# One decoder layer on one core: the part with additions on TensorE starts one tile earlier, and the third front carries 288 rows in place of 396

## The chip, the cores and the metric

The kernel runs on one core of a Trainium2 chip. The time is device time in microseconds (us) of one execution. Three executions of the kernel before are given, and one more that the hardware profiler recorded; all durations here are from that one.

## What is computed

One layer of a decoder for 1024 prompt tokens and 8 sequences of 8 new tokens, in fp32. The tokens are handled in 9 tiles of 128 (the last tile holds the 64 new tokens twice). Cut to what matters here:

```python
h = x @ w_in                       # u, v, q, k, v, memory q, 3 gates
a = spatial_gate(u, v)             # chunks of 128, and softmax attention into 256 memory tokens
b = stick_breaking(q, k, v)        # causal over the prompt; the new tokens over 2048 cached positions
x = LN1(alpha*x + ((sum of sigmoid(gate) * branch @ w_br) @ w_out))
# PEER, for each token t:
s1, s2 = top16(q1 . keys1), top16(q2 . keys2)       # 8 heads
idx, g = top16 of the 256 sums, softmax of them     # 128 experts per token
hid = (u_tab[idx] . x)                              # 128 dot products of 1024
y   = sum over k of g*gelu(hid[k]) * v_tab[idx[k]]
x = LN2(alpha*x + y)
```

## The kernel before

The 9 tiles go through the layer in three groups of 2, 3 and 4 tiles (`GROUPS`, L2161). The work on a group up to LN1 and the scores of the keys is its **front**. A front has stages that follow one another with a meeting of SyncE, TensorE, ScalarE and VectorE (`Gate`) between them: `project` (x @ w_in), `local` (spatial gate and memory attention), `prompt` (stick-breaking attention of prompt tiles), for the last group also `sample` (the new tokens over the paged cache), `sum` (gates and branches), `mix` (w_out and LN1) and `route` (queries and key scores of PEER). At the end of a front SyncE raises `tile_ready` by the group's tiles (L2275).

The PEER part (`Peer`, L1606) is written in **rows**: a tile has 128, four to a unit. A row is the gather, for all 128 tokens, of one expert: 8 KB for each token, of which the first half is from `u_tab` and the second from `v_tab`, so 1.05 MB. GpSimd issues it as an indirect DMA (L1698 in the fronts, L2025 behind them). VectorE makes the dot product with x1 (L1887, or L2117 behind the fronts), ScalarE the gelu for four rows, VectorE the coefficient (L1893) and then adds the scaled second half to y (L1903). The next tile's experts are picked between the rows of a tile (`TopK`, L1459): searches for the largest values, at 18 steps spread over the tile (`EARLY_PARTS`), or over its last quarter (`LATE_PARTS`) where the scores of the next tile come from a front that has not ended.

Two programs work on rows. Beside the second and third front, each stage calls `Background.vector` and `Background.scalar` (L142) at fixed places of its VectorE and ScalarE programs, and these put in as many rows as the stage's share in the table, divided over the places, up to a limit. There GpSimd has 8 row buffers, and a gather waits for the addition of the row 8 before it. Behind the third front `Peer.rest` (L1981) does what is left: it has 16 row buffers (8 more in the memory that the fronts no longer use), and TensorE makes the additions there, as products of a row with a diagonal matrix of the coefficients (L2066), two of 512 columns for each row, while VectorE only makes dot products and picks.

`late` and `tail` say where the change from one to the other lies. `late` is the tiles that stand last beside a front, tiles 1 and 4; `tail` is the first tile of the part with additions on TensorE, tile 5. The third front has the limit

```python
Background(peer, group["shares"], ((starts[g] - 1) * UNITS + LATE) * ROWS)   # g = 2: (4 * 32 + 24) * 4 = 608
```

so it carries the rows from 224 to 608 (the shares make 396, of which the last 12 find nothing to do), and `rest` first finishes rows 608 to 640 with additions on VectorE (`self.vector(v, per_tile, first * per_tile)`, L2146) and then does tiles 5 to 8, 448 rows (tile 8 has half as many).

Of the kernel before, what the change touches and what calls it, by code (L numbers as in the profile page):

```python
# [32 lines left out]
TT = PT + 1  # L33
# [18 lines left out]
ROWS = 4  # L52
# [11 lines left out]
class Steps:  # L64
# [3 lines left out]
    def __init__(self, sem, names, credit=1):  # L68
        self.sem, self.names, self.credit = sem, names, credit
        self.index = {n: i for i, n in enumerate(names)}  # L70
        assert len(self.index) == len(names)
        self.last = -1
# [1533 lines left out]
class Peer:  # L1606
# [12 lines left out]

    HALVES = ((slice(0, NEW), slice(0, TKN // 2)), (slice(NEW, P), slice(TKN // 2, TKN)))  # L1620

    def __init__(self, sem, dr, ph, n_tiles, late):
        self.dr, self.n_tiles, self.late, self.tail = dr, n_tiles, late, max(late) + 1
        self.lng = ph.sb("lng", [P, D])
        self.lnb = ph.sb("lnb", [P, D])
        self.iota = ph.sb("iota", [P, TOPK])
# [56 lines left out]
    def gather(self, block):  # L1683
# [49 lines left out]
        @block.gpsimd  # L1733
        def _(pool):
            for dst, src in ((self.lng[:], "ln2_g"), (self.lnb[:], "ln2_b"), (self.iota[:], "iota")):
                pool.dma_start(dst, dr[src]).then_inc(self.const_loaded, 16)
            load_score(pool, 0)

            n = 0
            for stop in sorted({0, *self.late}):  # L1740
                if stop - n > 1:
                    with pool.Fori(n, stop) as i:
                        tile(pool, i)
                elif stop - n == 1:
                    tile(pool, n)
                tile(pool, stop, late=stop in self.late)
                n = stop + 1
            assert n == self.tail
# [232 lines left out]
    def rest(self, block, sem, ph):  # L1981
# [28 lines left out]
        def _(pool):  # L2010
            def block_of_rows(n, i, half, first_block):
# [4 lines left out]
                for s in range(self.STAGE):  # L2016
# [10 lines left out]
                        in_offset=bass.IndirectOffsetOnAxis(ap=staged[half][:, s:s + 1], axis=0)  # L2027
                    ).then_inc(row_loaded[at % self.RING], 16)

            for n, units in tiles:  # L2030
                pool.wait_ge(self.picked, self.KSTEP * n + self.KSTEP)
                if n == last:
# [128 lines left out]
GROUPS = (  # L2161
    dict(tiles=2, shares=None),
    dict(tiles=3, shares=dict(project=69, local=27, prompt=42, sum=56, mix=18, route=31)),
    dict(tiles=4, shares=dict(project=83, local=32, prompt=44, sample=82, sum=82, mix=25, route=48)),
)
assert sum(g["tiles"] for g in GROUPS) == TT
MIX_PARTS_AHEAD = (4, 3, 1)
# [2 lines left out]
def build(nc, dr):  # L2170

    with nc.semaphore("unwaited") as unwaited:
# [68 lines left out]
        with ph.ctx, ExitStack() as own:  # L2241
            starts = [sum(x["tiles"] for x in GROUPS[:g]) for g in range(len(GROUPS) + 1)]
            with nc.Block() as block:

                peer = Peer(sem_of(own, "peer", lasting), dr, ph, TT, late=[s - 1 for s in starts[1:-1]])
                peer.gather(block)
                gate = Gate(sem_of(own, "gate", lasting)("passed"))

# [13 lines left out]

                for g, group in enumerate(GROUPS):
                    bg = NoBackground() if g == 0 else \
                        Background(peer, group["shares"], ((starts[g] - 1) * UNITS + LATE) * ROWS)
                    with ExitStack() as front_own:
                        made = []
                        coming = front(block, made, gate, front_own, bg, g, starts[g], group["tiles"], coming,
# [117 lines left out]
```

## Time and profile before

| | us |
|---|---|
| median of 3 executions | 4763.74 (4762.78 to 4778.71) |
| the profiled execution, its own time | 4760.8 |
| its span, first to last instruction | 4759.1 |
| VectorE busy | 3156.8 (66%) |
| TensorE matmul busy | 3287.7 (69%) |
| GpSimd busy | 1371.5 (29%) |
| ScalarE busy | 993.8 (21%) |

The span is 1.7 us shorter than the execution's time. A share of busy time is a mean over all stages; the three fronts and the part behind them have different limits, so the stages are to be read one by one. In the rows below PE is TensorE, DVE VectorE, ACT ScalarE, POOL GpSimd and SP SyncE; a letter q behind it is its queue of instructions.

### The profile page before, as it was taken

The numbers are of one execution on the slowest core, as the hardware profiler recorded it, in microseconds if no ns is written. First come the engines' busy times: TensorE is split into PE (matmuls) and PEld (weight loads), VectorE is DVE, ScalarE is ACT, GpSimd is POOL, SyncE is SP. The second block draws the span as 40 slices with busy tenths as digits, with TensorE's granted clock in tenths as the row PEclk, the third lists the DMA queues.
The fourth block names the chain that finished last, engine by engine and source line by source line (L and its number), as shares of the span: only waits on it lengthen the run. The fifth ranks groups of instructions, "written<-read, shape, count | busy, mean of one in ns | idle before, by whom it ended". The sixth has DMA issues, their size and how long they took to land. (4 is left out here: it accounts for less than half of the span.)

```text
span 4759.1 us, 38038 instructions
## 1 busy us (share of the span) xinstructions
PE 3287.7 (69%) x10576; PEld 1746.7 (37%) x10576; DVE 3156.8 (66%) x6031; ACT 993.8 (21%) x2018; POOL 1371.5 (29%) x1287
## 2 busy tenths in 40 slices
PE   8679975446978885456445547986805777777776
PEld 7467642334535332344211213433402333333332
DVE  0121377996777887899566566778596666766754
ACT  0120101343211011255223222221101111111111
POOL 0000033322223343322111112333234454444432
PEclk9789987567999997577577668998958899889989
DMA  5344489778999999756999998999869999999988
GB/s 210 112 150 177 166 351 368 279 261 304 367 373 368 349 388 386 289 192 219 349 398 410 406 401 303 380 370 357 321 238 402 421 421 421 421 421 421 421 356 336
DMA packets 312620, 1579.68 MB, mean 332 GB/s; under 512 B 36631, under 2 KB 96203, under 8 KB 155918
## 3 DMA queue, kind: packets, MB, share of 16 engines
q0 software_dynamic: 158288, 1151.42, 61.1%
q1 hardware_dynamic: 123614, 377.41, 20.8%
q10 hardware_dynamic: 30560, 49.03, 2.8%
q8 instruction: 64, 1.05, 0.1%
q14 instruction: 94, 0.77, 0.0%
HBM read 1526.49 MB, written 50.99 MB: 331 GB/s over the span
## 5 line engine op out<-in xcount | busy, mean ns | idle before, releaser
L1698 POOL DMA_INDIRECT peer_row<-in_peer_uv,peer_staged x640 | 775.7, 1212 | 2054.0 <-DVE peer_y L1903 1957.3
L1887 DVE SCALAR_TENSOR_TENSOR peer_row<-peer_row,peer_x 128x1024 f32<-128x1024 f32 x640 | 779.5, 1218 | 180.1 <-DMA peer_row<-in_peer_uv,peer_staged 149.7
L1903 DVE SCALAR_TENSOR_TENSOR peer_y<-peer_row,peer_coef,peer_y 128x1024 f32<-128x1024 f32 x640 | 817.2, 1277 | 0.0
L2066 PE MATMUL tail_y<-peer_row,tail_diag 128*128 128x512 f32 x896 | 442.8, 652 | 312.0 <-ACT tail_diag L2079 312.0
L2066 PE MATMUL tail_y<-tail_row,tail_diag 128*128 128x512 f32 x896 | 430.9, 638 | 128.4 <-ACT tail_diag L2079 128.4
L264 PE MATMUL pr_b<-pr_xT,pr_w 128*128 128x256 f32 (+2 forms) x1152 | 393.1, 505 | 89.4 <-ACT pr_st L305 39.8
L888 PE MATMUL gs_gp<-gs_xT,gs_w 128*128 128x256 f32 (+2 forms) x1152 | 393.1, 495 | 30.6 <-DMA gs_w<-in_w_gate 18.5
L2066 PEld LDWEIGHTS tail_y<-peer_row,tail_diag 128*128 128x128 f32 x896 | 182.1, 209 | 571.9 <-issue 386.0
L2025 POOL DMA_INDIRECT peer_row<-in_peer_uv,tail_staged x224 | 253.5, 1132 | 311.8 <-PE tail_y L2066 247.0
L2025 POOL DMA_INDIRECT tail_row<-in_peer_uv,tail_staged x224 | 257.3, 1149 | 278.1 <-PE tail_y L2066 238.7
L264 PEld LDWEIGHTS pr_b<-pr_xT,pr_w 128*128 128x128 f32 x1152 | 226.8, 198 | 254.3 <-issue 141.9
L2066 PEld LDWEIGHTS tail_y<-tail_row,tail_diag 128*128 128x128 f32 x896 | 178.7, 204 | 379.9 <-issue 211.2
L888 PEld LDWEIGHTS gs_gp<-gs_xT,gs_w 128*128 128x128 f32 x1152 | 223.2, 194 | 189.1 <-issue 123.6
L898 PE MATMUL gs_bp<-gs_brT,gs_w 128*128 128x256 f32 (+2 forms) x768 | 264.7, 493 | 25.8 <-DMA gs_brT<-scratch_mT 19.7
L1116 PE MATMUL rt_b<-mg_zT,rt_w 128*128 128x256 f32 (+2 forms) x768 | 254.4, 495 | 11.8 <-DVEq L100 6.5
L1787 ACT ACTIVATE peer_coef<-peer_hid 128x4 f32<-128x4 f32 x160 | 32.8, 205 | 1023.7 <-DVE peer_row L1887 1022.7
L2117 DVE SCALAR_TENSOR_TENSOR peer_row<-peer_row,peer_x 128x1024 f32<-128x1024 f32 x128 | 156.4, 1223 | 113.7 <-DMA peer_row<-in_peer_uv,tail_staged 106.3
L2117 DVE SCALAR_TENSOR_TENSOR tail_row<-tail_row,peer_x 128x1024 f32<-128x1024 f32 x128 | 156.5, 1223 | 103.5 <-DMA tail_row<-in_peer_uv,tail_staged 103.3
L653 PE MATMUL at_aTp<-at_ident,at_soft 128*128 128x128 f32 x288 | 70.1, 368 | 203.8 <-ACT at_soft L736 203.8
L1332 PE MATMUL sa_z<-sa_kc,sa_qpad 128*32 128x512 f32 x512 | 104.7, 962 | 141.3 <-DMA sa_kc<-in_cache_k 141.1
L264 PE MATMUL pr_b<-pr_w,pr_xT 128*128 128x512 f32 x432 | 192.8, 608 | 10.7 <-ACT pr_st L305 10.7
L2079 ACT ACTIVATE tail_diag<-tail_ident,peer_coef 128x128 f32<-128x128 f32 x448 | 143.1, 390 | 265.6 <-DVE peer_coef L1893 265.6
(216 smaller groups left out, 4304.2 us busy)
## 6 DMA issues: line engine op xcount, KB each, us to landing
sa_kc<-in_cache_k SPq DMA_DIRECT2D x128, 512.0 KB, 15.3
sa_vc<-in_cache_v SPq DMA_DIRECT2D x128, 512.0 KB, 14.0
pr_w<-in_w_in SPq DMA_DIRECT2D x27, 2048.0 KB, 10.8
gs_w<-in_w_gate SPq DMA_DIRECT2D x36, 1024.0 KB, 9.6
rt_w<-in_w_q SPq DMA_DIRECT2D x24, 1024.0 KB, 9.6
gs_w<-in_w_br SPq DMA_DIRECT2D x24, 512.0 KB, 4.8
gs_w<-in_w_br SPq DMA_DIRECT2D x12, 1024.0 KB, 8.3
mx_w<-in_w_out SPq DMA_DIRECT2D x12, 1024.0 KB, 9.9
```

The costliest lines, as they stand in the source:

```text
L264: last = pe.matmul(out, lhsT(k), rhs(k), start=k == 0, stop=k == KD - 1)
L888: last = pe.matmul(gate_ps[j % 2][:, 0:n], wbuf[ug % 3][:, k, mf * P:(mf + 1) * P], xT[:, k, c0:c0 + n], start=k == 0, stop=k == KD - 1)
L898: last = pe.matmul(branch_ps[j % 2][:, 0:n], wbuf[ub % 3][:, k, mf * P:(mf + 1) * P], brT[:, KOFF[b] + k, c0:c0 + n], start=k == 0, stop=k ...
L1116: last = pe.matmul(bank[j % 4][:, 0:n], wbuf[u % 3][:, k, b * P:(b + 1) * P], xT[:, k, c0:c0 + n], start=k == 0, stop=k == KD - 1)
L1332: last = pe.matmul(z[s][W * j:W * (j + 1), :], qpad[:, j, hh, :], kc[s][:, :, h * P:(h + 1) * P], start=hh == 0, stop=hh == HH - 1)
L1698: pool.indirect_dma_start(out=self.row[b][:], out_offset=None, in_=dr["peer_uv"], in_offset=bass.IndirectOffsetOnAxis(ap=self.staged[slot] ...
L1887: v.scalar_tensor_tensor(out=self.row[b][:, 0:D], in0=self.row[b][:, 0:D], scalar=1.0, in1=self.x1[:], op0=ALU.mult, op1=ALU.mult, accum_o ...
L1903: v.scalar_tensor_tensor(out=self.y[:], in0=self.row[b][:, D:2 * D], scalar=self.coef[:, col:col + 1], in1=self.y[:], op0=ALU.mult, op1=AL ...
L2025: pool.indirect_dma_start(out=row[at % self.RING][:], out_offset=None, in_=dr["peer_uv"], in_offset=bass.IndirectOffsetOnAxis(ap=staged[ha ...
L2066: done = pe.matmul(part[:], diag[r % (2 * ROWS)][:], row[place(j, k)][:, D + hf * 512:D + (hf + 1) * 512], start=j == 0 and k == 0, stop=j ...
L2079: act.activation(diag[r % (2 * ROWS)][:], ident[:], ACT.Copy, scale=self.coef[:, ROWS * j + k:ROWS * j + k + 1]).then_inc(diaged, 1)
L2117: v.scalar_tensor_tensor(out=u, in0=u, scalar=1.0, in1=self.x1_of(n)[:], op0=ALU.mult, op1=ALU.mult, accum_out=self.hid[:, col:col + 1]).t ...
```

## The change

Tile 4 is no longer a late tile. The part with additions on TensorE begins with it (`tail` 5 becomes 4), the third front ends at row 512, and its shares are a new row of the table. GpSimd waits for all nine tiles to be ready before it begins the last part, since its 8 further buffers lie in the fronts' memory.

```diff
-    def __init__(self, sem, dr, ph, n_tiles, late):
-        self.dr, self.n_tiles, self.late, self.tail = dr, n_tiles, late, max(late) + 1
+    def __init__(self, sem, dr, ph, n_tiles, late, tail):
+        self.dr, self.n_tiles, self.late, self.tail = dr, n_tiles, late, tail
...
-            for stop in sorted({0, *self.late}):
+            for stop in sorted({0, *self.late, self.tail - 1}):
...
+            pool.wait_ge(self.tile_ready, self.n_tiles)
             for n, units in tiles:
...
-    dict(tiles=4, shares=dict(project=83, local=32, prompt=44, sample=82, sum=82, mix=25, route=48)),
+    dict(tiles=4, shares=dict(project=72, local=14, prompt=10, sample=90, sum=72, mix=10, route=20)),
...
-                peer = Peer(sem_of(own, "peer", lasting), dr, ph, TT, late=[s - 1 for s in starts[1:-1]])
+                peer = Peer(sem_of(own, "peer", lasting), dr, ph, TT, late=[starts[1] - 1], tail=starts[2] - 1)
...
-                        Background(peer, group["shares"], ((starts[g] - 1) * UNITS + LATE) * ROWS)
+                        Background(peer, group["shares"], ((starts[1] - 1) * UNITS + LATE if g == 1 else peer.tail * UNITS) * ROWS)
```

The second front stays as it is: its limit is 224 rows in both. The new limit of the third is 4 * 32 * 4 = 512, and 224 + 288 = 512.

GpSimd where the last part begins, before. `L1698` is a gather of the part before it, `L2034` the copy of the picked indices of the tile, `L2038` the load of the next tile's scores.

```order
L1698 DMA peer_row<-in_peer_uv,peer_staged 128x2048 [waits peer_added]
L1730 REGISTER_ALU
L1730 COMPARE_AND_BRANCH
L2009 UNCONDITIONAL_BRANCH
L2034 COPY peer_index<-peer_index_next 128x128 [waits peer_picked]
L2038 DMA peer_score<-scratch_scores 128x2048 [waits peer_tile_ready,peer_indexed]
L2013 COPY tail_staged<-peer_index 128x32
L2025 DMA peer_row<-in_peer_uv,tail_staged 128x2048 [waits g1_local_act_steps,peer_added]
L2025 DMA peer_row<-in_peer_uv,tail_staged 128x2048 [waits peer_added] x7
L2025 DMA tail_row<-in_peer_uv,tail_staged 128x2048 x8
```

The same place in the change (lines behind it are one higher).

```order
L2009 UNCONDITIONAL_BRANCH
L2035 COPY peer_index<-peer_index_next 128x128 [waits peer_picked,peer_tile_ready]
L2039 DMA peer_score<-scratch_scores 128x2048 [waits peer_tile_ready,peer_indexed]
L2013 COPY tail_staged<-peer_index 128x32
L2025 DMA peer_row<-in_peer_uv,tail_staged 128x2048 [waits g1_local_act_steps,peer_added]
L2025 DMA peer_row<-in_peer_uv,tail_staged 128x2048 [waits peer_added] x7
L2025 DMA tail_row<-in_peer_uv,tail_staged 128x2048 x8
```

The copy of the indices, and with it every gather of the last part, now waits for `tile_ready` too, and the part holds five tiles instead of four.

VectorE near the end of the third front's `prompt` stage, before: `L683`, `L706`, `L711` and `L692` are the four operations on a piece of attention, `L1887` and `L1903` a row.

```order
L683 TENSOR_SCALAR at_positive<-at_z,at_bias 128x512
L706 SCALAR_TENSOR_TENSOR at_sums<-at_positive,at_sums,at_soft 128x512
L711 SCALAR_TENSOR_TENSOR at_soft<-at_z,at_bias,at_sums 128x512
L692 SCALAR_TENSOR_TENSOR at_soft<-at_positive,at_z 128x512
L1887 SCALAR_TENSOR_TENSOR peer_row,peer_hid<-peer_row,peer_x 128x1024
L1903 SCALAR_TENSOR_TENSOR peer_y<-peer_row,peer_coef,peer_y 128x1024
L683 TENSOR_SCALAR at_positive<-at_z,at_bias 128x512
L706 SCALAR_TENSOR_TENSOR at_sums<-at_positive,at_soft 128x384
L711 SCALAR_TENSOR_TENSOR at_soft<-at_z,at_bias,at_sums 128x384
L692 SCALAR_TENSOR_TENSOR at_soft<-at_positive,at_z 128x512
L1887 SCALAR_TENSOR_TENSOR peer_row,peer_hid<-peer_row,peer_x 128x1024
L1903 SCALAR_TENSOR_TENSOR peer_y<-peer_row,peer_coef,peer_y 128x1024
```

And in the change.

```order
L683 TENSOR_SCALAR at_positive<-at_z,at_bias 128x512
L706 SCALAR_TENSOR_TENSOR at_sums<-at_positive,at_soft 128x384
L711 SCALAR_TENSOR_TENSOR at_soft<-at_z,at_bias,at_sums 128x384
L692 SCALAR_TENSOR_TENSOR at_soft<-at_positive,at_z 128x512
L683 TENSOR_SCALAR at_positive<-at_z,at_bias 128x512
L706 SCALAR_TENSOR_TENSOR at_sums<-at_positive,at_sums,at_soft 128x512
L711 SCALAR_TENSOR_TENSOR at_soft<-at_z,at_bias,at_sums 128x512
L692 SCALAR_TENSOR_TENSOR at_soft<-at_positive,at_z 128x512
```

A row stood behind nearly each of the 48 pieces; now one stands behind each fifth.

## Rows read from the trace of the kernel before

**Rows 1.** Page, sections 1 and 2: busy times; DMA share in 40 slices.

```profile
PE 3287.7 (69%) x10576; PEld 1746.7 (37%) x10576; DVE 3156.8 (66%) x6031; ACT 993.8 (21%) x2018; POOL 1371.5 (29%) x1287
...
DMA  5344489778999999756999998999869999999988
```

**Rows 2.** Windows of the third front's seven stages, and two behind it; last columns PEclk, DMA, GB/s.

```profile
1550.90:1871.50 320.60, 260.00 (x576) 113.14 (x576) 275.80 (x615) 30.56 (x63) 123.11 (x107) 0.89 0.96 380
1871.50:2015.80 144.30, 61.28 (x192) 46.28 (x192) 115.34 (x202) 32.14 (x65) 44.10 (x41) 0.51 0.87 311
2015.80:2284.30 268.50, 159.47 (x696) 120.82 (x696) 256.43 (x366) 141.23 (x252) 62.78 (x57) 0.73 0.60 205
2284.30:2873.00 588.70, 298.84 (x2056) 105.37 (x2056) 364.06 (x727) 169.70 (x291) 98.66 (x103) 0.67 0.99 393
2873.00:3192.70 319.70, 282.11 (x640) 123.76 (x640) 246.14 (x346) 74.61 (x88) 103.87 (x102) 0.94 0.90 353
3192.70:3303.00 110.30, 67.72 (x160) 30.91 (x160) 84.03 (x121) 16.52 (x27) 30.59 (x31) 0.82 0.90 355
3303.00:3437.10 134.10, 126.51 (x384) 63.64 (x384) 87.41 (x117) 19.04 (x33) 43.12 (x41) 0.98 0.85 339
3437.10:3572.60 135.50, 0.00 (x0) 0.00 (x0) 122.22 (x304) 4.31 (x10) 48.57 (x44) 0.50 0.71 248
3572.60:4759.10 1186.50, 872.79 (x1792) 360.77 (x1792) 755.08 (x1701) 192.80 (x589) 518.33 (x466) 0.90 0.98 404
```

**Rows 3.** Page, section 5: dot product and addition of a row on VectorE.

```profile
L1887 DVE SCALAR_TENSOR_TENSOR peer_row<-peer_row,peer_x 128x1024 f32<-128x1024 f32 x640 | 779.5, 1218 | 180.1 <-DMA peer_row<-in_peer_uv,peer_staged 149.7
L1903 DVE SCALAR_TENSOR_TENSOR peer_y<-peer_row,peer_coef,peer_y 128x1024 f32<-128x1024 f32 x640 | 817.2, 1277 | 0.0
```

**Rows 4.** Windows: one whole tile of the last part, between two index copies.

```profile
3883.20:4211.40 328.20, 249.32 (x512) 103.09 (x512) 217.71 (x508) 54.17 (x167) 150.60 (x135) 0.92 1.01 421
```

**Rows 5.** Timeline of GpSimd and VectorE around the end of the third front.

```profile
3437.67 0.56 POOL L1691 DMA_DIRECT2D peer_score<-scratch_scores  x1 [32.55 <-SPq L2275]
...
3439.35 0.97 POOL L1698 DMA_INDIRECT peer_row<-in_peer_uv,peer_staged  x1 [0.92 <-POOL peer_staged L1709]
...
3446.81 1.23 DVE L1887 SCALAR_TENSOR_TENSOR peer_row<-peer_row,peer_x 128x1024 f32<-128x1024 f32 x1 [4.03 <-DMA peer_row<-in_peer_uv,peer_staged]
...
3572.64 1.09 POOL L2025 DMA_INDIRECT peer_row<-in_peer_uv,tail_staged  x1 [0.83 <-POOL tail_staged L2013]
...
3586.88 1.23 DVE L2117 SCALAR_TENSOR_TENSOR peer_row<-peer_row,peer_x 128x1024 f32<-128x1024 f32 x1 [7.09 <-DMA peer_x<-scratch_x]
```

**Rows 6.** Groups on VectorE between 2004 and 2284 us: the attention's own operations.

```profile
L711 DVE SCALAR_TENSOR_TENSOR at_soft<-at_z,at_bias,at_sums 128x512 f32<-128x512 f32 (+2 forms) x48 | 32.6, 679 | 1.0
L683 DVE TENSOR_SCALAR at_positive<-at_z,at_bias 128x512 f32<-128x512 f32 (+2 forms) x48 | 32.5, 677 | 11.7 <-PE at_z L644 11.0 <-PE at_z L640 0.7
L706 DVE TENSOR_TENSOR_SCAN at_sums<-at_positive,at_sums,at_soft 128x512 f32<-128x512 f32 x24 | 30.6, 1274 | 0.0
L692 DVE SCALAR_TENSOR_TENSOR at_soft<-at_positive,at_z 128x512 f32<-128x512 f32 (+2 forms) x48 | 29.3, 609 | 0.1
L706 DVE TENSOR_TENSOR_SCAN at_sums<-at_positive,at_soft 128x256 f32<-128x256 f32 (+2 forms) x24 | 22.7, 945 | 0.0
```

**Rows 7.** Timeline of TensorE: the last matmuls of `project` in the third front.

```profile
1798.64 44.32 PE L264 MATMUL pr_b<-pr_w,pr_xT 128*128 128x512 f32 x96 [3.46 <-ACT pr_st L305]
```

**Rows 8.** `local`: tiles 1 and 4 of the third group, then a tile of the first.

```profile
1892.69 0.77 PE L450 MATMUL lb_spat<-lb_ws,lb_gv 128*128 128x128 f32 x2 [7.33 <-DVE lb_gv L505]
...
1984.56 0.79 PE L450 MATMUL lb_spat<-lb_ws,lb_gv 128*128 128x128 f32 x2 [10.69 <-DVE lb_gv L505]
...
190.50:212.40 21.90, 12.55 (x49) 9.53 (x49) 6.42 (x12) 6.32 (x13) 0.00 (x0) 0.66 0.09 25
```

**Rows 9.** Chain of waits in `mix` and `route` of the third front.

```profile
3196.07 24.93 DMA mx_lnb<-in_ln_b
...
3303.05 111.73 PE rt_b L1116 x256
```

## The prediction

> **What bounds the kernel now.** I read the page first. No engine is busy over 69% of the span, and the DMA engines are near full in most slices of the second half [rows 1]. So the limit differs by stage, and the windows tell it [rows 2], by their last columns and by whichever engine is close to the length of the window. Behind the first 135 us of the last part the transfers are the limit: a whole tile between two index copies takes 328.2 us with the DMA share at 1.01 and 421 GB/s, while VectorE is busy 217.7 and TensorE 249.3 of it [rows 4]. That is 2.56 us for each of its 128 rows, and 1.05 MB at 421 GB/s is 2.49 us; the rest is the tile's scores, x1 and y. In the third front, `sample` is bound the same way (DMA 0.99, 393 GB/s, VectorE 364 of 589 us), `route` and most of `sum` by TensorE (126.5 of 134.1, 282 of 320), `prompt` by VectorE (256 of 268.5, DMA only 0.60), `project` by VectorE and DMA together (276 of 321, DMA 0.96), and `local` and `mix` by chains that go from engine to engine, into which the rows are put one by one (VectorE 115 of 144 and 84 of 110). The stretch from the front's end to the first gather of the last part, 135.5 us, holds the last 32 rows of tile 4 with all picks of tile 5 between them; VectorE is busy 122 us of it and the DMA share falls to 0.71.
>
> The rule by which I judge the change: 96 rows leave the front, and those with the 32 of the slow stretch are done in the last part. They are worth moving if they cost more where they are than the transfer time that they take behind.
>
> **What the last part costs now.** All of tile 4 is one more tile at the transfer limit: +328.2 us [rows 4]. The slow stretch goes: −135.5 us [rows 2]. The picks of tile 5 are not lost, they move into tile 4's 328 us, where VectorE has 110 us free, as it does for the other tiles. Then the beginning. Now the first gather of the last part starts 2.9 us after its index copy, among rows already under way, and the first dot product stands 14.2 us behind that gather, 7.1 of it a wait for x1 [rows 5]. In the change GpSimd may only begin when the front has ended. The nearest row is the late tile's own restart: score load at 3437.67, gather at 3439.35, its dot product at 3446.81, so 7.5 us for a first row [rows 5]. The index copy and its wait add about 1.2 us to those 1.7. Tile 4's x1 is asked for at the end of tile 3, so I expect no wait for it, but the score load is ahead of the first row (1 MB, 2.5 us). So +2.9 for the start and −4 (10 us in place of 14.2): the other 1186.5 us are unchanged. Sum for what follows the front: 328.2 − 135.5 + 2.9 − 4 = **+191 us**. The ends: +183 if the empty start costs nothing further, +205 if the buffers 4 to 7, which wait for the last four additions of tile 3, keep the transfers idle for 10 us.
>
> The price of 328 us stands on 421 GB/s. The Trainium skill, HBM Reference (Specifications (TRN2)), gives about 358 GB/s as what is effective per core and about 425 for a core that streams alone. This case's trace has the second. By the first figure the tile would be an estimated 386 us and the loss 58 us larger; the measured row decides.
>
> **What the front gives back.** VectorE needs 1.22 + 1.28 us for a row [rows 3], and its picks besides.
>
> `project`, 83 to 72 rows: VectorE is busy 275.8 us with 83 rows, 3.32 each; 11 rows are 36 us. TensorE's last matmul now ends at 1843.0 [rows 7], 28.5 us before the stage does; with fewer rows it also waits less for ScalarE, so it can end earlier too. −34 (ends: −24, if TensorE does not move and 4 us follow it, and −48).
>
> `local`, 32 to 14 rows: from tile 1 to tile 4 of the group TensorE's first product stands 91.9 us apart, 30.6 us a tile with 8 rows each; in the first group, without rows, 21.9 [rows 8]. Three or four rows a tile fit mostly where VectorE waits anyway, so 23 a tile: −30 (−20, if each row costs its share of the 8.7, and −35, if none is left).
>
> `prompt`, 44 to 10 rows: the attention's own VectorE work is 32.6 + 32.5 + 30.6 + 29.3 + 22.7 = 147.7 us [rows 6], and 10 rows with a few picks add 30. TensorE is busy 159 us at a granted clock of 0.73 and becomes the second limit. From 268.5 us with 256 busy I come to about 200: −69 (−50, if the chain from engine to engine then rules at 4.5 us a piece, and −85, close to VectorE's work alone).
>
> `sample`, 82 to 90 rows: 8 rows at 1.05 MB and 393 GB/s are 2.67 us each: +21 (0, if they fit in the 1% that is free and elsewhere, to +26).
>
> `sum`, 82 to 72: TensorE is busy for all but 38 us of it, and the later picks of tile 4, pairs and lookups, now fall here, so that VectorE's work hardly shrinks: −6 (0 to −25, the rows' transfer time).
>
> `mix`, 25 to 10: the stage starts with 24.9 us of waiting for its loads [rows 9], behind that VectorE alternates between rows and LN1. Fifteen rows are 37 us of VectorE; half or more of them stood in the chain, and the loads share the engines with fewer gathers: −22 (−12 to −37).
>
> `route`, 48 (36 done) to 20: 111.7 us of it are one unbroken run of products [rows 9]. −3 (0 to −8).
>
> Sum: −34 − 30 − 69 + 21 − 6 − 22 − 3 = **−143 us** for 96 rows, 1.5 us each, where the last part pays 2.5. Net +48 us on the profiled execution's 4760.8, so 4809; that execution is 2.9 us below the median, which is well inside what the runs show, and I give **4810 us**. The edits of the `Peer` constructor and of the list of stops change only which loop a tile is in, and cost nothing.
>
> **Rivals.**
> (a) The front gives back nearly what VectorE is relieved of. For it: `prompt` and `project` are at 0.95 and 0.86 of VectorE. Then `project` −45, `local` −35, `prompt` −85, `sample` 0, `mix` −35, `sum` −15, `route` −8, in all −223: net −32, 4729 us. Against it: it needs the strong end in nearly each stage. It decides once the 96 rows bring over 2.25 us each. One mechanism would carry much of it: granted clock. TensorE has 0.73 in `prompt` and 0.89 in `project` [rows 2], between the levels of 1.2 and 2.4 GHz; fewer waits there raise it. The Trainium skill, TensorE: Matmul & The Clock Gate (What's actually happening), has the clock follow how busy TensorE was. `sum` and `route`, at 0.94 and 0.98, have nothing to gain by it.
> (b) The two sides nearly cancel: front −165 to −213, of which `prompt` −80 and `mix` −30 are the most. Net −22 to +26, about 4770 us.
> (c) The front gives back little: the stages are chains and the rows stood in their gaps. `prompt` −50, `project` −24, `local` −20, `mix` −12, `sample` +26, no more: −80, and the start of the last part at +205: net +125 at the worst, about 4865. For it: in `prompt` TensorE's low clock and ScalarE's table loads remain. Against: VectorE's 95% there.
> (d) That the change does not do what it says I can exclude, since the order of instructions shows rows and tile moved.
>
> **How the numbers follow.** A difference of 0.5%, 24 us, is about what a measurement of this kernel can tell from no change. My forecast, net +27 to +75, has 0.56; (a) 0.12; (b) 0.19; (c) 0.13. So faster 0.12, same 0.19, slower 0.69. The range holds the forecast, most of (b) and of (c): 4755 to 4855; what lies outside is (a) and the worst of (c). The likeliest case alone is 4788 to 4840.
>
> **What would show it.** In the profile of the changed kernel: the third front should end near 3294 us, with `prompt` about 200 us and `sample` about 610. From there to the end should be 1513 us, at 421 GB/s from its first microseconds, with no stretch below it but the dip before the last tile. VectorE should make 96 + 32 fewer additions of rows (512), TensorE 256 more products of 512 columns. I am wrong on the front if `prompt` is shorter than 185 or longer than 220 us, on the last part if a whole tile 4 takes other than 320 to 330 us, and on the whole if the front gives back more than 190 us.

## The result and the profile after

The changed kernel takes 4823.23 us (median of 4, 4816.65 to 4825.97), the kernel before 4763.26 us beside it (median of 4, 4760.21 to 4778.71): a ratio of 1.0132, 95% interval 1.0115 to 1.015. (Ratios here are the recorded ones with their intervals, and can differ a little from the quotient of the two medians, here 1.0126.) It is slower by about 60 us; forecast were 4810 us and slower. The profiled execution took 4816.65 us, its span is 4814.8.

The page of the change, sections 1, 2 and 5: busy times, the DMA engines' share in 40 slices, dot product and addition of a row in the fronts.

```profile
PE 3496.4 (73%) x11088; PEld 1825.4 (38%) x11088; DVE 3013.4 (63%) x5905; ACT 1008.6 (21%) x2125; POOL 1359.5 (28%) x1259
...
DMA  5344499778999897339999988867999999999988
...
L1887 DVE SCALAR_TENSOR_TENSOR peer_row<-peer_row,peer_x 128x1024 f32<-128x1024 f32 x512 | 623.1, 1217 | 128.2 <-DMA peer_row<-in_peer_uv,peer_staged 105.0
...
L1903 DVE SCALAR_TENSOR_TENSOR peer_y<-peer_row,peer_coef,peer_y 128x1024 f32<-128x1024 f32 x512 | 653.4, 1276 | 0.0
```

VectorE makes 512 additions of rows, 128 fewer than in [rows 3], and TensorE's products rise from 10576 [rows 1] to 11088. These are 512 records more, four for each of the 128 rows, as in [rows 4], where the program has two products for a row. In `prompt`, which lost 34 of its 44 rows, the DMA share was 7, 5 and 6 in slices 17 to 19 [rows 1]; slices 17 and 18 now have a 3.

Windows of the change, the same stages as in [rows 2]: `project`, `local`, `prompt`, `sample`, `sum`, `mix`, `route`, then the 328.3 us behind the front's end, which is the length of a tile in [rows 4] and no event of this trace, and the rest.

```profile
1544.00:1841.70 297.70, 251.99 (x576) 110.78 (x576) 244.68 (x547) 30.61 (x61) 107.11 (x93) 0.92 0.95 370
1841.70:1962.10 120.40, 57.49 (x192) 43.20 (x193) 64.35 (x127) 29.91 (x59) 18.63 (x19) 0.59 0.66 220
1962.10:2146.70 184.60, 126.24 (x696) 96.41 (x696) 162.94 (x225) 116.98 (x226) 12.88 (x13) 0.89 0.31 100
2146.70:2770.50 623.80, 290.79 (x2056) 104.02 (x2056) 389.33 (x715) 174.41 (x296) 112.41 (x114) 0.67 0.98 386
2770.50:3088.80 318.30, 279.40 (x641) 123.06 (x641) 238.49 (x418) 65.09 (x77) 96.88 (x89) 0.94 0.83 323
3088.80:3171.60 82.80, 65.96 (x160) 30.27 (x160) 48.92 (x73) 10.79 (x19) 10.76 (x12) 0.87 0.70 267
3171.60:3306.40 134.80, 127.07 (x384) 63.79 (x384) 48.23 (x68) 21.21 (x32) 19.69 (x21) 0.97 0.57 214
3306.40:3634.70 328.30, 236.57 (x483) 97.93 (x484) 218.23 (x505) 52.68 (x162) 164.86 (x145) 0.88 1.01 416
3634.70:4814.80 1180.10, 897.09 (x1822) 369.80 (x1820) 748.44 (x1696) 194.05 (x593) 515.42 (x458) 0.91 0.98 405
```

Against [rows 2] the third front gives back 124 us: `project` −23, `local` −24, `prompt` −84, `sample` +35, `sum` −1, `mix` −27.5, `route` +1. What follows it is 1508.3 us long instead of 1321.4: +187. That makes +63; the front also began 7 us earlier, at 1544.0 and not 1550.9, through code that the change doesn't touch (it begins between 1544 and 1559 in all profiles of this study), so the two profiled spans differ by 55.7.

GpSimd and VectorE of the change at the start of the last part.

```profile
3306.48 0.29 POOL L2035 COPY peer_index<-peer_index_next 128x128 uint32<-128x128 uint32 x1 [38.03 <-SPq L2276]
...
3308.69 0.97 POOL L2025 DMA_INDIRECT peer_row<-in_peer_uv,tail_staged  x1 [0.84 <-POOL tail_staged L2013]
...
3315.74 1.23 DVE L2118 SCALAR_TENSOR_TENSOR peer_row<-peer_row,peer_x 128x1024 f32<-128x1024 f32 x1 [21.56 <-DMA peer_row<-in_peer_uv,tail_staged]
...
3319.17 1.27 POOL L2025 DMA_INDIRECT peer_row<-in_peer_uv,tail_staged  x1 [5.77 <-DVE peer_y L1903]
...
3643.50 1.22 DVE L2118 SCALAR_TENSOR_TENSOR peer_row<-peer_row,tail_x 128x1024 f32<-128x1024 f32 x1 [3.74 <-DMA peer_row<-in_peer_uv,tail_staged]
```

GpSimd stood 38 us at the end of the front for `tile_ready`. The first gather comes 2.2 us after the gate, its dot product 7 us later, and the fifth gather waits 5.8 us for the last additions of tile 3. The last line is the first dot product of tile 5: it stands 327.8 us behind that of tile 4, so that this is what tile 4 takes.

### The profile page after: what moved, and what is told of

Same layout as the page of the kernel before. It is cut to its first block and busy times, and to the rows that moved or that the text cites. A ratio compares the mean times of both kernels' runs of the same rounds, so it can differ in the third digit from the quotient of the medians.

```text
span 4814.8 us, 38932 instructions
## 1 busy us (share of the span) xinstructions
PE 3496.4 (73%) x11088; PEld 1825.4 (38%) x11088; DVE 3013.4 (63%) x5905; ACT 1008.6 (21%) x2125; POOL 1359.5 (28%) x1259
## 3 DMA queue, kind: packets, MB, share of 16 engines
q8 instruction: 68, 1.11, 0.1%
## 5 line engine op out<-in xcount | busy, mean ns | idle before, releaser
L1698 POOL DMA_INDIRECT peer_row<-in_peer_uv,peer_staged x512 | 612.0, 1195 | 1956.8 <-DVE peer_y L1903 1864.7
L2067 PE MATMUL tail_y<-peer_row,tail_diag 128*128 128x512 f32 x1152 | 571.4, 654 | 215.7 <-ACT tail_diag L2080 215.7
L1887 DVE SCALAR_TENSOR_TENSOR peer_row<-peer_row,peer_x 128x1024 f32<-128x1024 f32 x512 | 623.1, 1217 | 128.2 <-DMA peer_row<-in_peer_uv,peer_staged 105.0
L2067 PE MATMUL tail_y<-tail_row,tail_diag 128*128 128x512 f32 x1152 | 563.3, 647 | 151.2 <-ACT tail_diag L2080 151.2
L1903 DVE SCALAR_TENSOR_TENSOR peer_y<-peer_row,peer_coef,peer_y 128x1024 f32<-128x1024 f32 x512 | 653.4, 1276 | 0.0
L2025 POOL DMA_INDIRECT peer_row<-in_peer_uv,tail_staged x288 | 334.6, 1162 | 392.1 <-PE tail_y L2067 314.1
L2025 POOL DMA_INDIRECT tail_row<-in_peer_uv,tail_staged x288 | 335.1, 1163 | 356.5 <-PE tail_y L2067 302.0
L2067 PEld LDWEIGHTS tail_y<-tail_row,tail_diag 128*128 128x128 f32 x1152 | 233.1, 207 | 480.5 <-issue 277.3
L2118 DVE SCALAR_TENSOR_TENSOR peer_row<-peer_row,peer_x 128x1024 f32<-128x1024 f32 x160 | 195.7, 1224 | 173.7 <-DMA peer_row<-in_peer_uv,tail_staged 173.2
L2118 DVE SCALAR_TENSOR_TENSOR peer_row<-peer_row,tail_x 128x1024 f32<-128x1024 f32 x128 | 156.5, 1224 | 114.2 <-DMA peer_row<-in_peer_uv,tail_staged 113.9
L2118 DVE SCALAR_TENSOR_TENSOR tail_row<-tail_row,tail_x 128x1024 f32<-128x1024 f32 x128 | 156.6, 1223 | 102.7 <-DMA tail_row<-in_peer_uv,tail_staged 102.4
```

What stands on the lines that cost most here:

```text
L1698: pool.indirect_dma_start(out=self.row[b][:], out_offset=None, in_=dr["peer_uv"], in_offset=bass.IndirectOffsetOnAxis(ap=self.staged[slot] ...
L1887: v.scalar_tensor_tensor(out=self.row[b][:, 0:D], in0=self.row[b][:, 0:D], scalar=1.0, in1=self.x1[:], op0=ALU.mult, op1=ALU.mult, accum_o ...
L1903: v.scalar_tensor_tensor(out=self.y[:], in0=self.row[b][:, D:2 * D], scalar=self.coef[:, col:col + 1], in1=self.y[:], op0=ALU.mult, op1=AL ...
L2025: pool.indirect_dma_start(out=row[at % self.RING][:], out_offset=None, in_=dr["peer_uv"], in_offset=bass.IndirectOffsetOnAxis(ap=staged[ha ...
L2067: done = pe.matmul(part[:], diag[r % (2 * ROWS)][:], row[place(j, k)][:, D + hf * 512:D + (hf + 1) * 512], start=j == 0 and k == 0, stop=j ...
L2118: v.scalar_tensor_tensor(out=u, in0=u, scalar=1.0, in1=self.x1_of(n)[:], op0=ALU.mult, op1=ALU.mult, accum_out=self.hid[:, col:col + 1]).t ...
```

## The experiments

The main theory was that of the forecast: the tile costs its transfers, and the front gives back what each stage's limit allows, so that the table decides as much as the tile does. The rival was that the restart of the last part, or its wait, costs what is missing. Each kernel's stage lengths are gate to gate, from its own profile, so each is one execution; those of the runs that carry the argument stand here, and `last` is from the end of the front to the end.

| rows in the seven stages | project | local | prompt | sample | sum | mix | route | last |
|---|---|---|---|---|---|---|---|---|
| before: 83/32/44/82/82/25/36 | 320.6 | 144.4 | 268.5 | 588.7 | 319.9 | 110.1 | 134.6 | 1321.4 |
| change: 72/14/10/90/72/10/20 | 297.6 | 120.4 | 184.6 | 623.9 | 318.2 | 82.8 | 134.9 | 1508.3 |
| before, a second profile | 322.4 | 138.4 | 263.7 | 595.3 | 316.6 | 111.0 | 135.2 | 1319.2 |
| no rows: 0 in all | 265.1 | 100.2 | 151.7 | 438.4 | 294.8 | 70.7 | 139.0 | 2408.6 |
| before scaled: 60/24/32/60/60/18/34 | 269.8 | 123.8 | 235.1 | 539.1 | 308.4 | 104.1 | 141.2 | 1510.4 |
| into `sum`: 72/14/10/47/100/10/35 | 298.9 | 121.0 | 183.8 | 518.2 | 362.0 | 88.3 | 141.3 | 1509.7 |
| by price: 64/24/14/60/80/12/34 | 272.2 | 127.3 | 197.7 | 545.4 | 315.1 | 91.0 | 141.7 | 1510.7 |
| old code by price: 70/26/40/70/100/25/53 | 293.4 | 127.6 | 269.5 | 574.8 | 374.5 | 110.3 | 166.8 | 1320.4 |

The two profiles of the kernel before show how far a stage varies by itself: up to 6.6 us, and 4 us over the whole front. The difference of a few us in one stage, and a price read from it, is no firmer than that.

**The front without rows.** All shares 0; the last part then begins with the rows of the third front, added on VectorE.

```diff
-    dict(tiles=4, shares=dict(project=72, local=14, prompt=10, sample=90, sum=72, mix=10, route=20)),
+    dict(tiles=4, shares=dict(project=0, local=0, prompt=0, sample=0, sum=0, mix=0, route=0)),
...
-                self.vector(v, per_tile, first * per_tile)
+                self.vector(v, 4 * per_tile, first * per_tile)
```

(and the same count for ScalarE).

> The changed kernel with all shares of the third front at 0; all 288 rows are done behind it on VectorE. It gives the length of each stage without rows, so the price of the rows in it. Theory P (a row's price depends on the stage: nothing where TensorE is the limit, transfer time in sample): project 285 us (298 with 72 rows), local 108 (120 with 14), prompt 160 (185 with 10), sample 370 (624 with 90), sum 300 (318 with 72), mix 70 (83 with 10), route 131 (135 with 20). Rival theory U (a row costs its transfer time, 2.5 us, in every stage, since the transfers are the limit of the whole): project 118, local 85, prompt 160, sample 400, sum 138, mix 58, route 85 at the least. Under both the whole is slower than before by several hundred us, as 288 rows stand alone behind the front at 3 to 4 us each.

It took 5429.76 us (one run). `project`, `sum` and `route` stay at 265.1, 294.8 and 139.0 us with no row in them, where the rival theory of one price in all stages had 118, 138 and 85: rows do not cost their transfer time everywhere. The forecast lengths were 20 us too long in `project` and 68 too short in `sample`. Windows of `prompt` and `sample` there:

```profile
1924.67:2076.39 151.72, 114.50 (x696) 85.15 (x696) 137.08 (x192) 107.98 (x217) 0.00 (x0) 0.98 0.17 52
2076.39:2514.83 438.44, 250.13 (x2056) 95.44 (x2056) 136.32 (x274) 107.87 (x225) 0.00 (x0) 0.79 0.88 330
```

The front alone is 1459.9 us. The kernel before puts 384 rows into it for 1886.7 − 1459.9 = 426.8 us, 1.11 us each; the change 288 for 302.5 us. In `prompt` TensorE's busy time falls from 159.5 us to 126.2 to 114.5, and its granted clock rises from 0.73 to 0.89 to 0.98, as the rows leave. TensorE is then busy for 0.59, 0.68 and 0.75 of the stage: the less it waits between the same 696 products, the higher the clock and the less of its time they take. VectorE is busy for 137.1 of the 151.7 us even so, and is what the stage lasts by.

**The shares of the change, the code of before.** Tile 4 is again finished with additions on VectorE and 8 buffers; the third front carries the change's 288 rows. Only the line of shares differs from the kernel before; set against the change it reads:

```diff
-                peer = Peer(sem_of(own, "peer", lasting), dr, ph, TT, late=[starts[1] - 1], tail=starts[2] - 1)
+                peer = Peer(sem_of(own, "peer", lasting), dr, ph, TT, late=[s - 1 for s in starts[1:-1]])
...
-            pool.wait_ge(self.tile_ready, self.n_tiles)
```

(and `tail`, the list of stops and the limit as before).

> The kernel before with only the seven shares of the third front replaced by those of the change (288 rows), so that tile 4 is done behind the front with additions on VectorE and 8 row buffers, and the part with 16 buffers still begins at tile 5. My theory: the third front from its first stage to its end takes 1762 us as in the changed kernel (1886 before), within 8 us; tile 4 then takes 128 rows at 2.5 us of VectorE each, plus 61 us of picks, plus waits for rows that are only one unit ahead, 400 us in place of 328; the whole 4870 to 4920 us. Rival (the restart with empty buffers and the wait for all nine tiles cost the change much): then this kernel, which has no such wait for its gathers, does tile 4 in under 340 us and the whole is at or below the changed kernel's 4823.

It took 4916.81 us (one run). Its last part:

```profile
3328.52:4915.10 1586.58, 881.67 (x1792) 363.94 (x1792) 1116.69 (x2325) 205.82 (x627) 701.63 (x624) 0.80 0.95 385
```

1586.6 us against 1508.3, and `route` 148.2 against 134.9. The whole is in the forecast range; the front is 1777.7 us, 15 longer than the change's, of which 13 are `route` and were not forecast. So the two halves of the change have opposite signs: taking 96 rows out of the front by this table costs 4916.8 − 4760.8 = +156 us, and the rest of the change gives 4816.7 − 4916.8 = −100 us, of which 78 lie in the last part, 13 in `route` and 7 before the third front, where the profiles vary. Tile 4 with its start is far shorter in the changed code, wait and restart included: to the first dot product of tile 5 it takes 337 us there and 415 here. So it isn't this half that made the change slow; the loss is in what the front gave back.

**Another 288 rows: before's table, scaled.**

```diff
-    dict(tiles=4, shares=dict(project=72, local=14, prompt=10, sample=90, sum=72, mix=10, route=20)),
+    dict(tiles=4, shares=dict(project=60, local=24, prompt=32, sample=60, sum=60, mix=18, route=34)),
```

> The changed kernel with the shares of the kernel before scaled to 288 (project 60, local 24, prompt 32, sample 60, sum 60, mix 18, route 34). Theory P: project -5 us, local +10, prompt +54 (22 rows at 2.47 us, as they cost in the change), sample -80 (30 rows), sum -5, mix +13, route 0 against the changed kernel; whole -13, so about 4810 us. If instead the change's own table was the loss and the scaled one is right, the whole is at or below 4764. Theory U: 4823.

4780.76 us (one run), 42 us better than the change's median and 29 better than forecast. Its front is 1721.2 us, the change's 1762.4. `prompt` and `sample` moved as forecast (+50.5 and −84.8 us); the miss is `project`, whose 12 rows fewer brought 28 us and not 5.

**43 rows out of `sample`, into `sum` and `route`.**

```diff
-    dict(tiles=4, shares=dict(project=72, local=14, prompt=10, sample=90, sum=72, mix=10, route=20)),
+    dict(tiles=4, shares=dict(project=72, local=14, prompt=10, sample=47, sum=100, mix=10, route=35)),
```

> The changed kernel with 43 rows moved out of sample: 28 to sum (72 to 100) and 15 to route (20 to 35); 288 rows as before it. Theory P: sample gets shorter by 43 rows of transfer time at 2.67 us, 115 us (up to 190 at the 4.4 us a row by which it grew in the change); sum gets longer by 0 to 30 us, since VectorE there comes to 310 of 318 us; route stays within 3 us. Net -85 to -130, so about 4720 us, below the kernel before. Theory U: what sample gives back, sum and route take, net within 15 us, 4810 to 4835.

4777.76 us (median of 5), ratio 1.0049 to before, 1.0032 to 1.0067. `sample` fell by 105.7 us, 2.5 for each of 43 rows, close to the price of a row's transfer; but the 28 rows into `sum` cost 43.8 and the 15 into `route` 6.4. The forecast of 4720 us had at most 30 and 3 for them, and missed by 58 us.

**A table by price.** From these stages each row's price could be read. From 0 to 60 rows `project` grows by only 4.7 us, then 2.3 us for each row to 72. `local` pays 1.4 each up to 14. `prompt` pays 3.3 each for its first 10, then 2.3 and 2.8. `sample` pays 1.7 each up to 60, and 2.3 to 2.8 behind. `sum` pays about 0.3 each up to 82 and 2.3 behind. `route` takes 134 to 139 us with 0, 20 and 36 rows, but 141 in the changed code with 34 or 35. The small prices are within the spread of a stage.

```diff
-    dict(tiles=4, shares=dict(project=72, local=14, prompt=10, sample=90, sum=72, mix=10, route=20)),
+    dict(tiles=4, shares=dict(project=64, local=24, prompt=14, sample=60, sum=80, mix=12, route=34)),
```

> The changed kernel with its 288 rows put where the stages' lengths with 0, some and many rows showed them cheapest (project 64, local 24, prompt 14, sample 60, sum 80, mix 12, route 34). Theory P, read off those lengths: project 278, local 124, prompt 195, sample 539, sum 320, mix 88, route 141, in all 1685 us against 1762 in the change; the last part unchanged at 1509. So 75 us faster than the change, about 4745 us and 0.3% below the kernel before. Theory M (moving tile 4 behind the front loses by itself, whatever the table): the whole stays over 4790.

4755.42 us (median of 10), ratio 0.9992, 0.9975 to 1.0009: no different from before, where the forecast had 0.3% less, and 68 us below the change, where it had 75. Windows of its `project`, `sample` and `sum`:

```profile
1554.36:1826.53 272.17, 249.83 (x576) 110.62 (x576) 223.21 (x505) 30.52 (x59) 94.77 (x83) 0.96 0.95 374
...
2151.61:2696.99 545.38, 286.03 (x2056) 101.77 (x2056) 298.86 (x520) 151.91 (x272) 71.65 (x77) 0.69 0.98 385
2696.99:3012.04 315.05, 279.42 (x640) 123.24 (x640) 253.88 (x486) 73.18 (x86) 102.69 (x99) 0.94 0.91 350
```

The front is 72.0 us shorter than the change's with the same 288 rows: `sample` −78.5 and `project` −25.4, against +13.1 in `prompt` and +18.8 in `local`, `mix`, `sum` and `route` together. Now the 96 rows that left before's front bring 1886.7 − 1690.4 = 196.3 us, 2.04 each, and the last part is 189.3 us longer. So the change's slowness is its table: with the same code and another table the loss is gone. The tile's move is neither gain nor loss as far as these tables show it.

**Is the old code just as improvable?** The same prices for 384 rows in the kernel before.

```diff
-    dict(tiles=4, shares=dict(project=83, local=32, prompt=44, sample=82, sum=82, mix=25, route=48)),
+    dict(tiles=4, shares=dict(project=70, local=26, prompt=40, sample=70, sum=100, mix=25, route=53)),
```

> The kernel before, tile 4 late and the last part beginning at tile 5, with its 384 rows put by the same prices (project 70, local 26, prompt 40, sample 70, sum 100, mix 25, route 53). Theory P: project -28, local -14, prompt -11, sample -27, sum +42, route +6 us: 32 us faster than before, about 4723 to 4731. If the table before was already at its best, the run is within 10 us of the kernel before or slower.

4786.22 us (median of 6), ratio 1.0054, 1.0035 to 1.0073: slower, where 32 us less were forecast. `sum` and `route` there:

```profile
2814.56:3189.01 374.45, 294.41 (x641) 126.19 (x641) 304.22 (x474) 88.63 (x103) 137.13 (x125) 0.90 0.90 352
...
3299.30:3466.07 166.77, 131.77 (x384) 68.26 (x384) 129.66 (x172) 20.72 (x39) 66.79 (x62) 0.89 0.96 380
```

`sum` grew by 54.6 us for 18 rows, 3 each, although no engine is full (VectorE 304 of 374 us, DMA 0.90), and `route` by 32.2 for 17. The forecast had 42 and 6 us for the two. The prices hold only inside the range in which they were read. This table doesn't improve the old code; one table doesn't show that before's is its best.

**8 rows from `sample` to `sum`.** One share back to before's.

```diff
-    dict(tiles=4, shares=dict(project=72, local=14, prompt=10, sample=90, sum=72, mix=10, route=20)),
+    dict(tiles=4, shares=dict(project=72, local=14, prompt=10, sample=82, sum=80, mix=10, route=20)),
```

> The changed kernel with 8 rows moved from sample to sum (82 and 80). In the change sample grew by 35 us for 8 rows, where their transfer time is 21. If the price is the transfers, sample gets shorter by 19 to 24 us, to about 602; if the last rows of that share stand alone behind the stage's own work or block it, by 30 us or more, to 594 or less. sum grows by 0 to 8 us.

4812.95 us (one run). `sample` is 602.1 us, as forecast, 21.8 less than the change's: 2.7 us for each row, the forecast's price. `sum` took the eight for 3.9.

**The kernel before once more**, with a `route` share of 47 where 36 rows are left to do either way, so the same work.

> The kernel before once more (one excess row less in the share of route, the rows done are the same), for the length of its stages in a second execution. In the runs with 90 and 82 rows after the change, sample was 13 us longer than the 589 us of the kernel before even with the same 82 rows. If that is the spread of the stage, this run has up to 600 us; if it belongs to which rows fall there (tile boundary, scores and picks), it has 585 to 593 us. The other stages within 5 us of the first profile, the front from project on 1880 to 1893 us.

4758.61 us (one run), and its `sample` is 595.3 us where the first profile has 588.7. That is outside the 585 to 593 us that were to speak against spread. Together with the 587.6 of the last kernel below (the old code with an earlier copy), before's `sample` spreads by 7.7 us; 602.1 with the same 82 rows lies 7 to 15 above. So of the 35 us by which the change lengthened `sample` 22 are the eight rows, some are spread, and the rest is not settled.

**The first four gathers ahead of the wait.** The table by price, and GpSimd issues the first four rows of tile 4 before it waits for the ninth tile. They go to four of the 8 buffers that serve beside the fronts, so they don't need the fronts' memory.

```diff
-            pool.wait_ge(self.tile_ready, self.n_tiles)
...
+                if n == first:
+                    pool.tensor_copy(self.staged[0][:], self.index[:, 0:ROWS]).then_inc(self.staging, 1)
...
+                    for k in range(ROWS):
+                        pool.wait_ge(self.added, added_through(per_tile * first + k - len(self.row)))
...
+                        pool.indirect_dma_start(
...
+                    pool.wait_ge(self.tile_ready, self.n_tiles)
```

> The same table, and GpSimd fetches the first four rows of tile 4 as soon as the front's rows 504 to 507 are added, before the wait for all nine tiles, from buffers that lie outside the fronts' memory. It measures what the restart with empty buffers costs. My theory: four transfers (10 us) and the latency of a first row go under the route stage, so 10 to 13 us less than the run with the same table. Rival (restart costs nothing, since the transfers catch up): within 3 us of it.

4749.18 us (median of 10), ratio 0.9982, 0.9963 to 1.0001. In the profile the last part is 1504.3 us, 6.4 shorter than without, but `route`, beside which the four rows now come, is 146.1 us and so 4.4 longer. The medians differ by 6.2 us, which the intervals don't separate, where 10 to 13 were forecast. So the early gathers bring 2 us by the two stages and 6 by the medians, and the rival by which the restart costs nothing is not excluded.

**The stop before the last tile.** Before tile 8 GpSimd stands 28 to 30 us in both kernels, because VectorE moves half the indices together only when it has reached tile 8's own program. In the kernel with early gathers:

```profile
4554.11 0.19 DVE L2163 COPY peer_index_next<-peer_index_next 64x64 uint32<-64x64 uint32 x1
4554.75 0.29 POOL L2035 COPY peer_index<-peer_index_next 128x128 uint32<-128x128 uint32 x1 [29.49 <-DVE peer_index_next L2163]
```

The next edit makes that copy as soon as tile 8 is picked, beside the rows of tile 7. First on top of the kernel with early gathers:

```diff
+                    if part == ("total",) and n + 1 == last:
+                        rows, second = self.HALVES[1]
+                        v.wait_ge(self.picked, self.KSTEP * self.n_tiles)
+                        v.tensor_copy(self.index_next[rows, 0:self.TKN // 2], self.index_next[rows, second])\
+                            .then_inc(self.halved, 1)
...
-                if n == last:
-                    rows, second = self.HALVES[1]
...
```

> The run with early rows and the table by price, and besides the copy by which VectorE halves the last tile's indices is made as soon as tile 8 is picked, not after the last dot product of tile 7. In every profile so far GpSimd stands about 29 us before the last tile until this copy, and the transfers fall from 421 to 344 GB/s over 100 us, 18 us of transfer time. So 16 to 20 us less than with early rows alone: about 0.6% below the kernel before, the interval clear of 1. If the stop is hidden by the 16 buffers: within 4 us.

4747.29 us (median of 7), ratio 0.9969, 0.995 to 0.9988: the lowest ratio of the study, though its interval overlaps that of the kernel with early gathers alone. And alone, in the kernel before:

> The kernel before with the same early copy and nothing else. The same 16 to 20 us less than the kernel before, since its last part has the same stop. It says how much of the run with all three edits belongs to the tile moved, the table and the early rows: by my prices 10 us (0.2%) or less.

4752.77 us (median of 10), ratio 0.9981, 0.9968 to 0.9994. The two intervals overlap, so no run shows that moving the tile brings anything over the kernel before, even with a better table and early gathers. For both kernels 16 to 20 us less were forecast. In both the last part is only 6 to 9 us shorter (1504.3 to 1496.7; 1321.4 and 1319.2 to 1312.8), although the stop shrank by 19.5 us in the first:

```profile
4534.90 0.29 POOL L2035 COPY peer_index<-peer_index_next 128x128 uint32<-128x128 uint32 x1 [10.00 <-DVE peer_index_next L2160]
```

What the DMA engines moved between 4530 and 4580 us in the kernel with the stop, in 40 slices, and VectorE's last and first dot products around it; between the two, the packets of the 10 us from 4540 to 4550:

```profile
GB/s 419 419 419 419 426 393 144 26 26 26 26 26 26 26 26 26 26 20 0 0 7 0 125 380 413 387 439 413 406 433 413 433 426 426 419 419 433 433 439 419
```

```profile
DMA packets 36, 0.26 MB, mean 26 GB/s; under 512 B 4, under 2 KB 4, under 8 KB 4
...
q0 software_dynamic: 36, 0.26, 6.3%
```

```profile
4550.36 1.23 DVE L2129 SCALAR_TENSOR_TENSOR tail_row<-tail_row,tail_x 128x1024 f32<-128x1024 f32 x1 [1.26 <-DMA tail_row<-in_peer_uv,tail_staged]
4552.85 1.23 DVE L2129 SCALAR_TENSOR_TENSOR tail_row<-tail_row,tail_x 128x1024 f32<-128x1024 f32 x1 [1.25 <-DMA tail_row<-in_peer_uv,tail_staged]
...
4561.64 1.23 DVE L2129 SCALAR_TENSOR_TENSOR peer_row<-peer_row,peer_x 128x1024 f32<-128x1024 f32 x1 [7.34 <-DMA peer_row<-in_peer_uv,tail_staged]
```

For 19 us the rate is far below its 420 GB/s, since GpSimd issued no gathers, but rows go on landing 2.49 us apart for most of it, at 26 GB/s. That is 421 / 16, the rate of one DMA engine of the 16. The packets say the same: they keep 6.3% of 16 engines busy, one sixteenth, and by the trace each begins where the one before it ends, none beside another. For each of the 4 small packets there are 8 of 8 KB; a row is 128 packets of 8 KB, one for each token, and 8 is a sixteenth of it. So one engine works alone on its share of one row after another. A row is there when its last sixteenth is, and the engine that is behind sets the pace of rows. It had six rows still to bring when the others had none, and by the zeros of the line stood still for about 5 us; VectorE waited 7.3. The kernel gains about that much and not the 19 us of the other engines. Why this engine is behind no run here shows. The end of a kernel agrees. What the DMA engines moved in the last 78 us of the fastest kernel, and in the last 69 us of the kernel before, in 40 slices each:

```profile
GB/s 426 413 434 418 422 422 426 418 422 426 422 413 413 413 430 413 413 426 430 413 367 80 30 25 25 25 30 13 0 0 0 0 0 17 118 0 0 0 48 221
```

```profile
GB/s 417 422 427 422 427 417 422 422 408 422 427 422 417 422 417 422 417 422 422 417 422 422 422 422 351 52 0 0 0 0 0 0 0 152 0 0 0 0 111 192
```

Without the stop the trail of 25 to 30 GB/s stands at the end, for about 11 us; with it there is none, as it would be if the late engine caught up in the stop.

## Why the prediction was right, and where it was off

**The last part, +191: right.** It grew by 187. Tile 4 takes 327.8 us from its first dot product to that of tile 5, where [rows 4] gave 328.2; the picks of tile 5 fitted beside it. (Between index copies it is 305.5 us, as GpSimd starts with empty buffers and then runs ahead by 16 rows.) The restart was forecast at 7.5 us from the first gather to its dot product and took 7.0, and at 10 us from the front's end, where it took 9.3. Against the 10 us allowed for buffers 4 to 7 stands a wait of 5.8. The 421 GB/s of the row held: by the lower figure that was weighed tile 4 would have taken an estimated 58 us more than it does.

**The front, −143: right in kind, 19 too much.** The terms that were too hopeful are `sample` by 14 us, `project` by 11, `local` by 6, `sum` by 5 and `route` by 4; `prompt` gave 15 more than its term and `mix` 5, so that the total is as near as it is partly because errors of both signs met. `project`: −34 forecast, −23 measured. VectorE was relieved of 31 us there (36 forecast), and the last product of TensorE, 292 us behind the start before and 276 now, did move, but is still followed by 22 us, where 28.5 followed it before. Without any rows the stage is 265 us, and it reaches 270 to 275 with 60 to 64 rows, against TensorE's 250 us of work. `local` gave 24 and not 30. `sample` was priced correctly per row (2.67 forecast, 2.7 measured), but grew by 35 and not 21: it moved 241.0 MB in place of 231.6, the rows' 8.4 MB and 1.0 of a load of scores that wasn't in the sum, 24 us at 393 GB/s, and it moved them at 386 GB/s, 11 more. Why the rate fell stays open. `mix` gave 27.5 (22 forecast), `sum` 1 (6), `route` nothing (3).

**`prompt`, −69: too small, and past its own bound.** The text put the mistake at under 185 us; the stage took 184.6. The sum had VectorE's work, 147.7 + 30, and 22 us of chain on top. The chain was right: VectorE is busy 162.9 of 184.6 us, so 21.7 are idle. The work was 15 us too much. The sum of the mean durations in [rows 6] is not time that passes: the records of operations that follow one another can overlap. (The dot product of 1.23 us at 4561.64, at the stop above, has VectorE's next record at 4562.79, 0.08 us before its end.) Without any row the same 192 operations have the same durations, 148 us together, and keep VectorE busy for 137.1. So the failed term is the attention's own 147.7 us, and 10 of the 15 us are it. A busy time from a window doesn't have this fault.

The granted clock did rise as rival (a) has it: 0.73 [rows 2] to 0.89, with 33 us less of TensorE's time for the same products. By the Trainium skill, TensorE: Matmul & The Clock Gate (What's actually happening), the clock follows how busy TensorE was; the rows agree, with TensorE busy for 0.59 of the stage before and for 0.68 now. That this shortened `prompt` is not shown: VectorE stayed its limit, and its idle time in the stage grew, from 12 to 22 us. In the other stages the clock moved less: `project` from 0.89 to 0.92, `local` from 0.51 to 0.59, `mix` from 0.82 to 0.87, and `sample` stayed at 0.67.

**The rivals.** (a), −223 in the front, and (b), −165 to −213, fell with −124, and (c), −80, did too. In `prompt` alone (a) was right: −85, measured −84. Over the seven stages VectorE was relieved of 232 us, and the front gave back 124 of them. The time that the text gives for the worst of (c) is a slip: −80 and +205 end at 4886 us, not 4865. But (b) describes what the tile's move can do: with the table by price the front gives 196 and the time is that of before. The forecast took the change's table as given and costed it, which was right for the time; that the table and not the tile made the difference was seen only by running another.

**Net.** The sum said +48; the stages give +63 and the medians +60. The forecast of 4810 is 13 us low, within its range. Two of its signs came out otherwise than stated, `prompt` with 184.6 us against the bound of 185 and `sample` with 624 against 610, and their errors, +15 and −14 us in the gain, cancel.

## What to carry to other kernels

Background work has no one price: read for each stage the price of its next unit, from at least two fillings, and don't extend it past the last one read (`sum` took 82 rows for 25 us and 18 more for 55). When work is moved out of a stage, first move it out of the stages whose price is that of the place it goes to; here 96 rows of a bad choice brought 124 us and of a good one 196, for a place that costs 189. An idle resource of many parallel parts is idle only when its last part is: look at when the consumer starved, not at the mean share. And take an engine's work in a stage from its busy time, not from the sum of its operations' durations, which was 10 us too long here in 137.

## What was not expected of the hardware

- A stop of the gathers costs less than the DMA share says. The engines' mean share fell for about 19 us, while rows kept landing every 2.49 us at 26 GB/s in all, and the removal of the stop gained 6 to 9 us. The Trainium skill, DMA: Bandwidth & Descriptors (Why a DMA increments its semaphore by 16 and not by 1), has the up to 16 engines of one DMA finish independently and the semaphore count them; the trace agrees as far as one engine's packets go on alone when the others have none and the rows land at its pace, and shows in addition that one can be some 15 us of work behind the rest.
- TensorE's 696 products of `prompt` took 159.5, 126.2 and 114.5 us of its time at granted clocks of 0.73, 0.89 and 0.98, with 44, 10 and no rows beside them. Such a mean lies between the two levels of 1.2 and 2.4 GHz.
- `sum` with 100 rows has no full engine (VectorE 0.81, TensorE 0.79 and DMA 0.90 of 374 us) and still pays 3 us a row. That each row above 82 stands in the chain is a reading and was not tested. In the changed code 100 rows made it 362.0 us, 12 less; what makes those 12 was not tried.
